# Where the sums of squares of eight RMS norms are taken: GpSimd's additions, or accumulating matmuls of TensorE

## The chip, the cores and the metric

The kernel runs on one core of one Trainium2 chip. The metric is the device time of one execution in microseconds (us). A core has TensorE (PE in the profile; its weight loads are listed apart, as PEld), VectorE (DVE), ScalarE (ACT), GpSimd (POOL) and the queue SP, from which most DMAs are issued. Matmuls write to PSUM, the other operands lie in SBUF.

## The reference, cut to what matters

Two layers work on 512 latent tokens and 256 context tokens of 1024 channels. Each layer has four RMS norms over all channels: before the token mixer, on its output, before the MLP, and on the MLP's output. The last layer needs only the latent rows from its mixer output on.

```
def rms_norm(x, g):
    xf = x.astype(jnp.float32)
    y = xf * lax.rsqrt(jnp.mean(xf * xf, axis=-1, keepdims=True) + NORM_EPS)
    return (y * g.astype(jnp.float32)).astype(x.dtype)
...
    for l in range(DEPTH):
...
        h = rms_norm(x, g_pre_mix[l]) * (1.0 + sc1) + sh1
        y, yc = token_mixer(h, hc, p, rope_hd, rope_mla, not last)
        x = x + gt1 * rms_norm(y, g_post_mix[l])
        h = rms_norm(x, g_pre_mlp[l]) * (1.0 + sc2) + sh2
        x = x + gt2 * rms_norm(sq_relu_mlp(h, w_mlp1[l], w_mlp2[l]), g_post_mlp[l])
```

## The kernel before

Activations lie transposed: 128 channels on the partitions, tokens along the free dimension, so the 1024 channels are 8 tiles (`KT`) of 128x768 fp32, or 128x512 where only the latent rows count. Each engine has a program of its own, written out by hand in the order in which it runs; the engines are held together by semaphores alone. There is no scheduler: what stands behind a waiting instruction in an engine's program waits too.

A norm is called by its layer `l` and by `which`, 0 to 3 in the order of the reference, and its number is n = 4l + which. Each goes through the same steps:

- ScalarE squares the tiles one by one (`squares`, line 616; in the output projection, norm 1, the squares come right out of PSUM at line 857, behind the copy of line 856) into `sq[:, 0..7]`.
- The eight squares are added into `sq[:, 0]`: by GpSimd (`sum_squares`, line 493, seven additions, each of which waits for its square) in norms 0, 2 and 3, and by VectorE (`add_square`, line 904) in norm 1.
- TensorE's `ssq` waits for the last addition and sums over the 128 partitions: one matmul for each block of 128 tokens, with the squares as weights and one column of ones moving (6 matmuls for 768 tokens, 4 for 512). An fp32 matmul stands as two rows, called passes here, in the trace: 12 or 8.
- ScalarE takes the root (line 620), VectorE the reciprocal (line 912), and `ssq` spreads the result over the partitions with 128x128 matmuls into `rs` in PSUM.
- VectorE multiplies: `post` (lines 957 and 959, norms 1 and 3, which update `xT` tile by tile and so feed the squares of the next norm) or `normed_parts` (lines 934 and 941, norms 0 and 2, which feed the next projection).

Around it TensorE's program is: at the kernel's start two of four `modulate` groups (rows of the modulation weights, 32-column weights and 512 moving columns), then norm 0, the other two groups, `mod_columns` (matmuls with 2 moving columns) and the input projection. From there on the layer runs through attention, the recurrent scan, the output projection, norm 1, 22 matmuls of `keep_clock` (15 in the last layer; each 512 columns wide, into an unused bank, result not read), norm 2, the MLP, one modulation group of the next layer, norm 3. The second layer begins with three more modulation groups, each of which waits for its four weight slabs from DRAM, then `mod_columns`, norm 0 and its projection.

GpSimd's program has the additions between `splits`, in which it divides fp32 weight slabs into two parts for the products (lines 471 and 474); a split frees its slab for the next DMA.

Of the kernel before, what the change touches and what calls it, by code (L numbers as in the profile page):

```python
# [20 lines left out]
ACT = mybir.ActivationFunctionType  # L21
# [4 lines left out]
ds = bass.ds  # L26

P = 128
DM = 1024
KT = DM // P  # L30
LAT = 512
CTX = 256
TOK = LAT + CTX
NBL, NBC = LAT // P, CTX // P
NB = NBL + NBC
DEPTH = 2
NZ = 20
NMOD = 48
SLOTS = 4
# [68 lines left out]
def backbone(nc, xT_d, cT_d, pcol_d, constf_d, constm_d, rope_d, wmask_d, wmod_d, win_d, wout_d, w1_d, w2_d,  # L108
             uq_d, ukv_d, w2a2_d, g2_d, ln_d, smask_d, out_d):
    with ExitStack() as ctx:  # L110
# [6 lines left out]
        def sem(name):  # L117
            return ctx.enter_context(nc.semaphore(name))
# [4 lines left out]
        zT, slab, work = flat[:, 0:F_SLAB], flat[:, F_SLAB:F_WORK], flat[:, F_WORK:FLAT]  # L123
# [14 lines left out]
        ps = ctx.enter_context(nc.psum_tensor("ps", [P, 4096], F32))  # L138
# [7 lines left out]
        ident, ones, bd = (kf[:, k * P:(k + 1) * P] for k in (K_ID, K_ONES, K_BD))  # L146
# [45 lines left out]
        yT = zv[:, 0:KT, :]  # L192
        sq = zv[:, KT:2 * KT, :]

        NS, RS = 3400, 2560
        rs = ps[:, RS:RS + TOK]
        rcol = small[:, 80:80 + NB]

# [61 lines left out]
        s_eps = sem("s_eps")  # L260
        s_sq = sem("s_sq")
        s_ssq = sem("s_ssq")
        s_acc = sem("s_acc")
        s_rec = sem("s_rec")
        s_rs = sem("s_rs")
# [5 lines left out]
        s_ev = sem("s_ev")  # L271
# [80 lines left out]
        SQ = 3 * KT  # L352
# [103 lines left out]
        def _(pool):  # L456
# [30 lines left out]

            def sum_squares(l, which):

                t = TOK if which == 0 or l < DEPTH - 1 else LAT  # L490
                for k in range(1, KT):
                    pool.wait_ge(s_sq, SQ * l + max(which - 1, 0) * KT + k + 1)
                    ins = pool.tensor_tensor(sq[:, 0, 0:t], sq[:, 0, 0:t], sq[:, k, 0:t], ALU.add)  # L493
                    if k < KT - 1:
                        ch.link(ins)
                ins.then_inc(s_acc, 1)

            for l in range(DEPTH):

                sum_squares(l, 0)  # L500
                splits(NZ // SLOTS, 1, F_IN[l], TILES * l)
                pool.memset(vD[:, 0, :], 0.0)
                pool.memset(vD[:, 5, :], 0.0).then_inc(s_pads, 1)
# [81 lines left out]

                pool.wait_ge(s_rout, 2 * (l + 1))
                splits(KT // SLOTS, 1, F_OUT[l], TILES * l + T_OUT)
                sum_squares(l, 2)
                splits(FFG, 4, F_MLP[l], TILES * l + T_MLP, FFG * (2 * KT - 2) * l)
                sum_squares(l, 3)  # L590

# [2 lines left out]
        def _(act):  # L594
            nc_ = nc.scalar
# [36 lines left out]
            for l in range(DEPTH):  # L632
# [219 lines left out]
                with act.Fori(0, KT // SLOTS) as i:  # L852
                    for q in range(SLOTS):
                        act.wait_ge(s_tile[q], 1 + i + (TILES * l + T_OUT + 1))
                        src = ps[:, (q % 2) * 1024:(q % 2) * 1024 + t]
                        nc_.activation(zT[:, ds(i * (SLOTS * TOK) + q * TOK, t)], src, ACT.Copy)
                        nc_.activation(zT[:, ds(i * (SLOTS * TOK) + (KT + q) * TOK, t)], src, ACT.Square).then_inc(s_ev, 1)
                root(4 * l + 1, nbk)
                squares(l, 2, xv)
                root(4 * l + 2, nbk)  # L860
# [20 lines left out]
        def _(dve):  # L881
# [18 lines left out]

            def add_square(l, k, t):

                dve.wait_ge(s_ev, 1 + 60 * l + NZ + k + 1)
                ins = V.tensor_tensor(sq[:, 0, 0:t], sq[:, 0, 0:t], sq[:, k, 0:t], ALU.add)
                if k < KT - 1:
                    ch.link(ins)
                else:
                    ins.then_inc(s_acc, 1)
# [43 lines left out]
            def post(l, which):  # L952

                t = TOK if l < DEPTH - 1 else LAT
                inverse_root(4 * l + which, t)
                for k in range(KT):
                    ch.link(V.tensor_tensor(yT[:, k, 0:t], yT[:, k, 0:t], rs[:, 0:t], ALU.mult))  # L957
                    for s, a, b in segs(l, True):
                        ins = V.scalar_tensor_tensor(out=xv[:, k, a:b], in0=yT[:, k, a:b],  # L959
                                                     scalar=gains[:, l, which, k, s:s + 1],  # L960
                                                     in1=xv[:, k, a:b], op0=ALU.mult, op1=ALU.add)
                    ins.then_inc(s_xup, 1)

            for l in range(DEPTH):
# [284 lines left out]
                    V.tensor_tensor(o_lo[:, f, 0:t], ps[:, (f % 2) * 1024:(f % 2) * 1024 + t], o_hi[:, f, 0:t],  # L1249
                                    ALU.subtract).then_inc(s_otl, 1)  # L1250

                for k in range(1, KT):
                    add_square(l, k, t)
                post(l, 1)
                before_mlp(l)

# [22 lines left out]
        def _(pe):  # L1279
            def mm(out, lhsT, rhs, start=True, stop=True):  # L1280
                return pe.matmul(out, lhsT, rhs, start=start, stop=stop)  # L1281
# [20 lines left out]
                        ins = mm(out, w2, hi[:, k, a:b], False, k == KT - 1)  # L1302
                return ins

            def ssq(l, which):

                n = 4 * l + which
                nb = NB if which == 0 or l < DEPTH - 1 else NBL
                pe.wait_ge(s_acc, n + 1)
                for b in range(nb):  # L1310
                    ins = mm(ps[:, NS + b:NS + b + 1], sq[:, 0, b * P:(b + 1) * P], ones[:, 0:1])
                ins.then_inc(s_ssq, 1)
                pe.wait_ge(s_rec, n + 1)
                for b in range(nb):
                    ins = mm(ps[:, RS + b * P:RS + (b + 1) * P], rcol[:, b:b + 1].to_broadcast([P, P]), ident)
                ins.then_inc(s_rs, 1)

            def keep_clock(o, n):

                for _ in range(n):  # L1320
                    mm(ps[:, o:o + 512], ident, kf[:, 0:512])
# [32 lines left out]
            for l in range(DEPTH):  # L1354
# [484 lines left out]
                        product(o_hi, o_lo, (q % 2) * 1024, q, i + fills[0], t).then_inc(s_tile[q], 1)  # L1839
                fills[0] += KT // SLOTS  # L1840
                ssq(l, 1)
                keep_clock(0, 22 if l < DEPTH - 1 else 15)
                ssq(l, 2)

                with pe.Fori(0, FFG) as i:
                    for k in range(KT):
# [135 lines left out]
```

## Time and profile before

| what | value |
|---|---|
| median of 3 runs | 2626.95 us (2624.87 to 2628.62) |
| the profiled execution's own time | 2628.45 us |
| its span, first to last instruction | 2626.7 us |
| PE busy | 2367.7 us (90%) |
| DVE / ACT / POOL busy | 1061.3 (40%) / 681.9 (26%) / 807.5 us (31%) |
| additions of line 493 (POOL) | 42, 76.8 us busy |
| mean granted TensorE clock | 0.937 of full speed |

Times in the rows below are us from the span's start. 1.75 us of the execution lie outside its span. The granted clock is a share of 2.4 GHz: 1.00 is 2.4 GHz, 0.50 is 1.2 GHz, and a value between is the mean over a stretch in which it changed. One matmul of the program is two rows of the trace where both operands are plain fp32.

### The profile page before, as it was taken

The numbers are of one execution on the slowest core, as the hardware profiler recorded it, in microseconds if no ns is written. First come the engines' busy times: TensorE is split into PE (matmuls) and PEld (weight loads), VectorE is DVE, ScalarE is ACT, GpSimd is POOL, SyncE is SP. The second block draws the span as 40 slices with busy tenths as digits, with TensorE's granted clock in tenths as the row PEclk, the third lists the DMA queues.
The fourth block names the chain that finished last, engine by engine and source line by source line (L and its number), as shares of the span: only waits on it lengthen the run. The fifth ranks groups of instructions, "written<-read, shape, count | busy, mean of one in ns | idle before, by whom it ended". The sixth has DMA issues, their size and how long they took to land.

```text
span 2626.7 us, 45927 instructions
## 1 busy us (share of the span) xinstructions
PE 2367.7 (90%) x19150; PEld 1927.5 (73%) x19150; DVE 1061.3 (40%) x1647; ACT 681.9 (26%) x1129; POOL 807.5 (31%) x562
## 2 busy tenths in 40 slices
PE   5998899887889799999999699888997988999997
PEld 3888466666868488888888478756675976688885
DVE  2000554546562651413232420256437563733443
ACT  3001344452221221111111220134443122312221
POOL 2431333003213323322232544133203204544443
PEclk8998999987999799999999699899988899999998
DMA  6120022100012012211211422002210012233331
GB/s 237 57 101 24 1 96 83 45 21 2 4 36 63 16 57 61 61 63 64 64 61 59 152 64 102 17 13 84 96 53 2 3 35 64 69 94 93 96 96 64
DMA packets 45403, 162.40 MB, mean 62 GB/s; under 512 B 5504, under 2 KB 5504, under 8 KB 45024
## 3 DMA queue, kind: packets, MB, share of 16 engines
q1 hardware_dynamic: 44480, 157.89, 18.1%
q0 software_dynamic: 800, 2.69, 0.3%
q8 instruction: 99, 1.62, 0.3%
q14 instruction: 24, 0.20, 0.0%
HBM read 158.46 MB, written 2.10 MB: 61 GB/s over the span
## 4 chain that ended last, share of the span: by engine, by line
PE 78%; DVE 12%; ACT 4%; issue 3%; DMA 1%; POOL 1%; SPq 0%; ACTq 0%; POOLq 0%; DVEq 0%
PE ps L1281 75%; PE ps L1509 2%; DVE small L1046 1%; DVE part_h L941 1%; DVE hT L934 1%; DVE xT L959 1%; POOL flat L493 1%; DVE flat L1265 1%; DMA flat<-wmod_dram 1%; DVE flat L1021 1%; DVE flat L1018 1%; ACT flat L725 1%; DVE flat L957 1%; PE ps L1767 0%; ACT flat L661 0%
## 5 line engine op out<-in xcount | busy, mean ns | idle before, releaser
L1281 PE MATMUL ps<-part_hi,wparts 128*128 128x512 f32 (+1 forms) x3072 | 813.2, 352 | 24.2 <-DVE part_h L941 8.1
L1281 PE MATMUL ps<-flat 64*64 64x32 f32 (+9 forms) x8728 | 611.5, 266 | 92.1 <-ACT flat L725 31.8
L1281 PEld LDWEIGHTS ps<-flat 64*64 64x64 f32 (+3 forms) x8728 | 485.2, 156 | 216.3 <-issue 113.6
L1281 PEld LDWEIGHTS ps<-part_hi,wparts 128*128 128x128 f32 x3072 | 543.6, 190 | 113.0 <-DVE part_h L941 14.6
L474 POOL TENSOR_TENSOR wparts<-flat,wparts 128x1024 fp32r<-128x1024 f32 x184 | 440.5, 2394 | 544.8 <-ACT wparts L870 539.0
L1281 PE MATMUL ps<-part_h,wparts 128*128 128x512 f32 (+1 forms) x1344 | 474.5, 353 | 0.0
L1281 PE MATMUL ps<-part_mlp,wparts 128*128 128x512 f32 (+1 forms) x1536 | 417.8, 359 | 11.3 <-DVE part_h L941 11.3
L1281 PE MATMUL ps<-part_lo,wparts 128*128 128x512 f32 x960 | 340.7, 355 | 0.0
L1281 PEld LDWEIGHTS ps<-part_mlp,wparts 128*128 128x128 f32 x1536 | 275.6, 191 | 59.8 <-DVE part_h L941 10.8
L870 ACT ACTIVATE wparts<-flat 128x1024 fp32r<-128x1024 f32 x112 | 118.8, 1061 | 704.3 <-PE ps L1281 704.3
L1281 PEld LDWEIGHTS ps<-part_h,wparts 128*128 128x128 f32 x1344 | 257.7, 192 | 32.1 <-issue 0.2
L1265 DVE TENSOR_TENSOR flat<-flat 128x768 f32<-128x768 f32 (+1 forms) x64 | 160.2, 2503 | 213.8 <-ACT flat L874 213.5
L471 POOL CAST wparts<-flat 128x1024 fp32r<-128x1024 f32 x72 | 74.8, 1039 | 414.7 <-PE ps L1281 176.1
L1281 PEld LDWEIGHTS ps<-part_lo,wparts 128*128 128x128 f32 x960 | 181.9, 189 | 24.9
L1272 DVE TENSOR_TENSOR flat<-flat,ps 128x768 f32<-128x768 f32 (+1 forms) x64 | 52.5, 820 | 359.8 <-PE ps L1281 359.8
L994 DVE RECIPROCAL small<-small 128x48 f32<-128x48 f32 x2 | 0.9, 452 | 349.7 <-ACT small L664 349.7
L1281 PE MATMUL ps<-kf 128*128 128x512 f32 x226 | 107.2, 632 | 3.8 <-ACT flat L799 3.8
L1046 DVE TENSOR_REDUCE small<-ps 128x1 f32<-128x768 f32 (+1 forms) x88 | 71.4, 812 | 93.8 <-PE ps L1281 93.3
L493 POOL TENSOR_TENSOR flat<-flat 128x768 f32<-128x768 f32 (+1 forms) x42 | 76.8, 1830 | 90.1 <-ACT flat L616 88.3
L657 ACT ACTIVATE flat<-ps 128x768 f32<-128x768 f32 (+1 forms) x40 | 30.8, 770 | 281.4 <-PE ps L1281 281.4
L1281 PE MATMUL ps<-kf,flat 128*128 128x2 f32 (+1 forms) x372 | 71.6, 326 | 33.5 <-POOL flat L493 17.7
L713 ACT ACTIVATE flat<-ps,small 128x768 f32<-128x768 f32 (+1 forms) x88 | 69.0, 784 | 120.6 <-DVE small L1046 115.2
(199 smaller groups left out, 2157.3 us busy)
## 6 DMA issues: line engine op xcount, KB each, us to landing
flat<-w_dram SPq DMA_DIRECT2D x128, 512.0 KB, 3.5
flat<-wmod_dram SPq DMA_DIRECT2D x94, 512.0 KB, 5.1
flat<-win_dram SPq DMA_DIRECT2D x40, 512.0 KB, 3.6
flat<-wout_dram SPq DMA_DIRECT2D x16, 512.0 KB, 3.9
xT<-xT_dram SPq DMA_DIRECT2D x8, 384.0 KB, 6.3
flat<-rope_dram SPq DMA_DIRECT2D x2, 1024.0 KB, 5.6
out_dram<-xT SPq DMA_DIRECT2D x8, 256.0 KB, 2.0
flat<-wmask_dram SPq DMA_DIRECT2D x2, 768.0 KB, 7.0
```

The source lines that it names most:

```text
L471: ch.link(pool.tensor_copy(whi[q % 2], src))
L474: pool.tensor_tensor(wlo[q % 2], src, whi[q % 2], ALU.subtract).then_inc(s_used[q], 1)
L493: ins = pool.tensor_tensor(sq[:, 0, 0:t], sq[:, 0, 0:t], sq[:, k, 0:t], ALU.add)
L657: nc_.activation(zv[:, tile, 0:t], ps[:, (q % 2) * 1024:(q % 2) * 1024 + t], ACT.Copy).then_inc(s_ev, 1)
L713: nc_.activation(prob[:, h % 2, 0:w], src, ACT.Exp, bias=small[:, h:h + 1], accum_out=small[:, 16 + h:17 + h]).then_inc(s_P, 1)
L725: nc_.activation(probT[:, h % 2, 0:w], ps[:, 2048:2048 + w], ACT.Copy).then_inc(s_pta, 1)
L870: nc_.activation(whi[q % 2], slab[:, q * SLAB:(q + 1) * SLAB], ACT.Copy).then_inc(s_whi, 1)
L1046: ins = V.tensor_reduce(nm, src, AX.X, ALU.max, negate=True)
L1265: ch.link(V.tensor_tensor(raw, raw, raw, ALU.mult))
L1272: V.tensor_tensor(yT[:, k, 0:t], yT[:, k, 0:t], ps[:, o:o + t], ALU.add).then_inc(s_ev2, 1)
L1281: return pe.matmul(out, lhsT, rhs, start=start, stop=stop)
L1509: ins = pe.transpose(ps[:, c:c + P], prob[:, h % 2, b * P:(b + 1) * P], ident)
```

## The change

In norms 0 and 2 no engine adds squares any more: TensorE's `ssq` runs its matmuls over all eight tiles, waits for each square as it comes, and accumulates in PSUM, in a bank of its own (2048). In norms 1 and 3 the adding engine (VectorE, GpSimd) still adds tiles 0 to 6, and TensorE accumulates that sum and the last tile. The block of 22 (15) `keep_clock` matmuls ahead of norm 2 is gone; in its place one stands behind each of the first seven tiles of norm 2. In the output projection ScalarE squares before it copies, with a semaphore of its own.

```
-        NS, RS = 3400, 2560
+        NS, RS = 2048, 2560
...
             def sum_squares(l, which):
-                t = TOK if which == 0 or l < DEPTH - 1 else LAT
-                for k in range(1, KT):
+                t = TOK if l < DEPTH - 1 else LAT
+                for k in range(1, KT - 1):
                     pool.wait_ge(s_sq, SQ * l + max(which - 1, 0) * KT + k + 1)
                     ins = pool.tensor_tensor(sq[:, 0, 0:t], sq[:, 0, 0:t], sq[:, k, 0:t], ALU.add)
...
-                sum_squares(l, 0)
                 splits(NZ // SLOTS, 1, F_IN[l], TILES * l)
...
                 splits(KT // SLOTS, 1, F_OUT[l], TILES * l + T_OUT)
-                sum_squares(l, 2)
                 splits(FFG, 4, F_MLP[l], TILES * l + T_MLP, FFG * (2 * KT - 2) * l)
...
-                        nc_.activation(zT[:, ds(i * (SLOTS * TOK) + q * TOK, t)], src, ACT.Copy)
-                        nc_.activation(zT[:, ds(i * (SLOTS * TOK) + (KT + q) * TOK, t)], src, ACT.Square).then_inc(s_ev, 1)
+                        nc_.activation(zT[:, ds(i * (SLOTS * TOK) + (KT + q) * TOK, t)], src, ACT.Square).then_inc(s_osq, 1)
+                        nc_.activation(zT[:, ds(i * (SLOTS * TOK) + q * TOK, t)], src, ACT.Copy).then_inc(s_ev, 1)
...
-                for k in range(1, KT):
+                for k in range(1, KT - 1):
                     add_square(l, k, t)
+                dve.wait_ge(s_ev, 1 + 60 * l + NZ + KT)
                 post(l, 1)
...
-            def ssq(l, which):
+            def ssq(l, which, fill=0):
...
-                pe.wait_ge(s_acc, n + 1)
-                for b in range(nb):
-                    ins = mm(ps[:, NS + b:NS + b + 1], sq[:, 0, b * P:(b + 1) * P], ones[:, 0:1])
+                for k in range(KT) if which in (0, 2) else (0, KT - 1):
+                    if which in (0, 2):
+                        pe.wait_ge(s_sq, SQ * l + which // 2 * KT + k + 1)
+                    elif k == 0:
+                        pe.wait_ge(s_acc, 2 * l + (which + 1) // 2)
+                    elif which == 1:
+                        pe.wait_ge(s_osq, KT * (l + 1))
+                    else:
+                        pe.wait_ge(s_sq, SQ * (l + 1))
+                    for b in range(nb):
+                        ins = mm(ps[:, NS + b:NS + b + 1], sq[:, k, b * P:(b + 1) * P], ones[:, 0:1],
+                                 k == 0 and b == 0, k == KT - 1 and b == nb - 1)
+                    if k < KT - 1:
+                        keep_clock(0, fill)
                 ins.then_inc(s_ssq, 1)
...
                 ssq(l, 1)
-                keep_clock(0, 22 if l < DEPTH - 1 else 15)
-                ssq(l, 2)
+                ssq(l, 2, 1)
```

How this stands in TensorE's program at three places; `kf,flat 128x1` are the sums of squares, `kf,small 128x128` the spreading of the reciprocals, `flat,silu 32x512` the modulation groups, `pick,hT 128x2` the `mod_columns`, `kf 128x512` the `keep_clock` matmuls. First the kernel's start, norm 0 of layer 0, as a difference:

```order
L1281 MATMUL ps<-flat,silu 32x512 x16
-L1281 MATMUL ps<-kf,flat 128x1 x6
+L1281 MATMUL ps<-kf,flat 128x1 x48
L1281 MATMUL ps<-kf,small 128x128 x6
L1281 MATMUL ps<-flat,silu 32x512 x10
```

Nothing has changed places; between the second and the third modulation group there are 48 matmuls in place of 6. Next the stretch between layer 0's output projection and its MLP, before:

```order
L1281 MATMUL ps<-kf,flat 128x1 x6
L1281 MATMUL ps<-kf,small 128x128 x6
L1281 MATMUL ps<-kf 128x512 x22
L1281 MATMUL ps<-kf,flat 128x1 x6
L1281 MATMUL ps<-kf,small 128x128 x6
```

and of the change (the pair of rows is there seven times, of which two stand here):

```order
L1281 MATMUL ps<-kf,flat 128x1 x12
L1281 MATMUL ps<-kf,small 128x128 x6
L1281 MATMUL ps<-kf,flat 128x1 x6
L1281 MATMUL ps<-kf 128x512
L1281 MATMUL ps<-kf,flat 128x1 x6
L1281 MATMUL ps<-kf 128x512
...
L1281 MATMUL ps<-kf,flat 128x1 x6
L1281 MATMUL ps<-kf,small 128x128 x6
```

The 22 wide matmuls, which stood ahead of the wait for the sum, are now 7, and each stands behind the wait for a square. Last the start of layer 1, behind its last product of the MLP, of the change:

```order
L1281 MATMUL ps<-flat,silu 32x512 x8
L1281 MATMUL ps<-kf,flat 128x1 x12
L1281 MATMUL ps<-kf,small 128x128 x6
L1281 MATMUL ps<-flat,silu 32x512 x24
L1281 MATMUL ps<-pick,hT 128x2 x16
L1281 MATMUL ps<-kf,flat 128x1 x48
L1281 MATMUL ps<-kf,small 128x128 x6
L1281 MATMUL ps<-kf 128x512 x3
```

Before, the x12 (norm 3 of layer 0) and the x48 (norm 0 of layer 1) were x6 each; all 48 stand behind the last modulation group and `mod_columns`.

## Rows read from the trace of the kernel before

**Rows 1.** The page: the chain that ended last, shares of the span by engine.

```profile
PE 78%; DVE 12%; ACT 4%; issue 3%; DMA 1%; POOL 1%; SPq 0%; ACTq 0%; POOLq 0%; DVEq 0%
```

**Rows 2.** Timeline, kernel's start: start, duration, engine, line, operation, count, [idle before <-releaser].

```profile
13.95 5.97 ACT L616 ACTIVATE flat<-xT 128x768 f32<-128x768 f32 x8 [8.54 <-DMA xT<-xT_dram]
...
24.22 1.92 PE L1281 MATMUL ps<-flat,silu 128*32 128x512 f32 x16 [1.42 <-DMA flat<-wmod_dram]
...
28.79 2.13 PE L1281 MATMUL ps<-kf,flat 128*128 128x1 f32 x12 [2.65 <-POOL flat L493]
```

**Rows 3.** Windows: stretch, length, busy of PE, PEld, DVE, ACT, POOL, clock, DMA.

```profile
28.00:31.00 3.00, 2.13 (x12) 2.05 (x12) 0.00 (x0) 0.14 (x2) 0.74 (x1) 0.74 1.03 411
...
1676.00:1680.00 4.00, 4.00 (x20) 4.00 (x21) 0.00 (x0) 0.00 (x0) 0.00 (x0) 0.50 0.00 0
```

**Rows 4.** Timeline and chain: passes of few columns, at three places.

```profile
864.20 1.41 PEld L1281 LDWEIGHTS ps<-kf,flat 128*128 128x128 f32 x12 [2.96 <-DVE flat L904]
...
1671.89 15.52 PE L1281 MATMUL ps<-kf,flat 128*128 128x2 f32 x72 [3.01 <-ACT flat L661]
...
623.70 40.23 PE ps L1281 x984
```

**Rows 5.** Timeline, layer 0 from the output projection's end to norm 2.

```profile
861.58 0.81 ACT L856 ACTIVATE flat<-ps 128x768 f32 x1 [6.82 <-PE ps L1281]
...
866.28 2.93 PE L1281 MATMUL ps<-kf,small 128*128 128x128 f32 x12 [0.58 <-DVE small L912]
...
869.00 19.12 PE L1281 MATMUL ps<-kf 128*128 128x512 f32 x44
...
870.24 1.15 DVE L959 SCALAR_TENSOR_TENSOR xT<-flat,gain,xT 128x512 f32<-128x512 f32 x2
...
871.42 0.84 ACT L616 ACTIVATE flat<-xT 128x768 f32<-128x768 f32 x1 [5.42 <-DVE xT L959]
...
872.29 1.15 DVE L959 SCALAR_TENSOR_TENSOR xT<-flat,gain,xT 128x512 f32<-128x512 f32 x2
...
874.34 2.69 DVE L959 SCALAR_TENSOR_TENSOR xT<-flat,gain,xT 128x512 f32<-128x512 f32 x2
...
897.88 2.72 PE L1281 MATMUL ps<-kf,flat 128*128 128x1 f32 x12 [9.75 <-POOL flat L493]
```

**Rows 6.** Windows: the MLP's first product of layer 0, columns as in rows 3.

```profile
914.00:916.00 2.00, 1.65 (x3) 0.84 (x3) 2.00 (x5) 1.01 (x3) 0.00 (x0) 0.50 0.00 0
```

**Rows 7.** Timeline, PE at the start of layer 1.

```profile
1491.56 3.64 PE L1281 MATMUL ps<-flat,silu 128*32 128x512 f32 x16 [7.88 <-DMA flat<-wmod_dram]
...
1495.96 6.99 PE L1281 MATMUL ps<-pick,hT 128*128 128x2 f32 x32 [0.77 <-ACT hT L637]
...
1502.81 2.70 PE L1281 MATMUL ps<-kf,flat 128*128 128x1 f32 x12
...
1506.45 2.93 PE L1281 MATMUL ps<-kf,small 128*128 128x128 f32 x12 [0.94 <-DVE small L912]
```

**Rows 8.** Timeline, layer 1 from the output projection's end to the MLP.

```profile
2223.52 1.24 PE L1281 MATMUL ps<-kf,flat 128*128 128x1 f32 x8 [2.06 <-DVE flat L904]
...
2228.05 0.34 PEld L1281 LDWEIGHTS ps<-kf 128*128 128x128 f32 x1 [0.52 <-issue]
...
2228.94 0.63 ACT L616 ACTIVATE flat<-xT 128x512 f32<-128x512 f32 x1 [3.88 <-DVE xT L959]
...
2242.61 1.05 PE L1281 MATMUL ps<-kf,flat 128*128 128x1 f32 x8 [0.45 <-POOL flat L493]
...
2247.46 2.44 DVE L941 SCALAR_TENSOR_TENSOR part_h<-hT,modT,part_mlp 128x512 fp32r<-128x512 f32 x1
...
2250.49 0.74 DVE L941 SCALAR_TENSOR_TENSOR part_h<-hT,modT,part_mlp 128x512 fp32r<-128x512 f32 x1
```

**Rows 9.** Timeline, the kernel's end.

```profile
2599.03 8.14 POOL L493 TENSOR_TENSOR flat<-flat 128x512 f32<-128x512 f32 x6
...
2609.16 1.18 PE L1281 MATMUL ps<-kf,flat 128*128 128x1 f32 x8 [2.84 <-POOL flat L493]
```

More of the change, by code:

```diff
@@ L262, in backbone @@
         s_ssq = sem("s_ssq")
+        s_osq = sem("s_osq")
         s_acc = sem("s_acc")
@@ L488, in sum_squares @@
             def sum_squares(l, which):
-                t = TOK if which == 0 or l < DEPTH - 1 else LAT
-                for k in range(1, KT):
+                t = TOK if l < DEPTH - 1 else LAT
+                for k in range(1, KT - 1):
                     pool.wait_ge(s_sq, SQ * l + max(which - 1, 0) * KT + k + 1)
                     ins = pool.tensor_tensor(sq[:, 0, 0:t], sq[:, 0, 0:t], sq[:, k, 0:t], ALU.add)
-                    if k < KT - 1:
+                    if k < KT - 2:
                         ch.link(ins)
@@ L901, in add_square @@
             def add_square(l, k, t):
-                dve.wait_ge(s_ev, 1 + 60 * l + NZ + k + 1)
+                dve.wait_ge(s_osq, KT * l + k + 1)
                 ins = V.tensor_tensor(sq[:, 0, 0:t], sq[:, 0, 0:t], sq[:, k, 0:t], ALU.add)
-                if k < KT - 1:
+                if k < KT - 2:
                     ch.link(ins)
```

## The prediction

> **What bounds the kernel now.** I read the chain first: 78% of what ended last is TensorE [rows 1], so whatever is added to TensorE's program where it runs without a gap is paid in full, and GpSimd's additions cost only where TensorE waits for them. I then went through the eight norms in the timeline, to see for each what TensorE does just before the sum and what it waits for, and last through the windows for the granted clock, since the new matmuls come in two prices.
>
> In norm 0 of layer 0 the squares are done at 19.92, the second modulation group at 26.14, and TensorE stands idle for 2.65 us until GpSimd's last addition [rows 2]. In norm 2 of layer 0 VectorE's update of a tile takes 1.15 us while GpSimd is quiet and 2.69 while it adds; tiles come 2.05 us apart at first, and TensorE waits 9.75 us for the last addition [rows 5]. So the additions do hold up the chain. At the start of layer 1 they do not: the modulation groups wait for slabs from DRAM (7.88 us before the last), and norm 0's sum follows `mod_columns` without a gap [rows 7].
>
> **The price of a new matmul.** Each is two passes. At 2.4 GHz twelve weight loads of such a sum take 1.41 us, 0.1175 a pass. The layer's other thin matmuls, 72 passes with 2 columns or 1 (they too accumulate squares), take 15.52 us, 0.2156 a pass [rows 4], and in the midst of them the granted clock is 0.50 although TensorE is busy for 4.00 of 4.00 us [rows 3]: 1.2 GHz, so a run of thin passes did not raise the clock there, for 15 us. Nor does it hold it: in norm 0 of layer 0 the last wide matmul ends at 26.14, and in 28 to 31 the mean clock is 0.74 with thin passes in it [rows 2, 3]; (0.74 - 0.50) / 0.50 of 3 us is 1.44, so the clock fell at 29.4. I take 0.2156 wherever no wide matmul ran shortly before, and 0.1175 up to such a fall. Bounds from the rows: 0.1175 throughout above; below, the 64-row matmuls of the scan, 984 passes in 40.23 us, 0.041 each [rows 4]. I take neither, since they differ in clock or in form from what is added, while the 72 are the same form.
>
> **Part by part.** Six sums, in order of time.
>
> Norm 0 of layer 0: 96 passes in place of 12. They start at 26.14, 2.65 us earlier. To 29.4 that is 3.3 / 0.1175 = 28 passes; the other 68 at 0.2156 are 14.7 us, so the end is 44.1 instead of 30.92 (28.79 + 2.13): +13.2. Everything behind it on TensorE (spreading, two modulation groups, `mod_columns`, the projection) follows without another wait, so this is paid in full. Ends: all at 2.4 GHz +6.6, all at 1.2 GHz +15.9.
>
> Norms 1 and 2 of layer 0. The square before the copy and the missing seventh addition: the first six matmuls of norm 1 start as the projection ends (about 861.4, just ahead of the copy that waits for it) and take 1.41; the square is done at 861.58 + 0.81 = 862.39, under that cover; six more take 1.41, to 864.2, against 865.6: -1.4. (Were the square later than the cover, it would set the time itself.) The copy, now behind the square, is done at about 863.2, well before VectorE needs it. The first square of norm 2 then ends at 871.42 + 0.84 - 1.4 = 870.9 [rows 5]. GpSimd is quiet now, so squares come 2.05 us apart. TensorE has for each tile 12 thin passes and one `keep_clock` of two wide ones: at 1.2 GHz 2.59 + 2 x 0.86 = 4.31 (a wide pass starts 0.34 + 0.52 us after the one before [rows 8]), at 2.4 GHz 1.41 + 2 x 0.435 = 2.28 (19.12 us for 44 [rows 5]). Either is more than 2.05: TensorE becomes the bound of this norm. It enters the norm after the spreading matmuls and some 3 us of waiting that the 22 `keep_clock` matmuls used to fill; those 22 were all at 2.4 GHz because they came without a gap. I take 1.2 GHz: even the MLP's first product, three 512-column passes in 2 us, stayed at 0.50 [rows 6], and here the wide part is 1.72 of each 4.31 us. So 870.9 + 7 x 4.31 + 2.59 = 903.7 against 897.88 + 2.72 = 900.6: +3.1, with norm 1's gain in it. The other end, 2.4 GHz: 888.4, -12.2. GpSimd's first two splits for the MLP run while the output projection ends; their slabs and buffers are free by then, so they hide under it and under norm 1.
>
> Norm 3 of layer 0: TensorE's side gains under 1 us, but the modulation groups behind it wait for DRAM [rows 7]: 0. Without that wait it would be -0.9. GpSimd's release of VectorE here is hidden by the same wait.
>
> Norm 0 of layer 1: 96 passes directly behind `mod_columns`, in TensorE's order behind the last group although all squares are ready: 96 x 0.2156 = 20.7 from 1502.81. The spreading starts 0.67 after the last load (864.20 + 1.41 to 866.28 in [rows 4, 5]), at 1524.1 instead of 1506.45 [rows 7]: +17.7. Nothing covers it; GpSimd's splits for the projection are early. At 2.4 GHz it would be +8.2.
>
> Norms 1 and 2 of layer 1, 512 tokens: the same -1.4 (the sum started at 2223.52), so the first square ends at 2228.94 + 0.63 - 1.4 = 2228.2. A tile is 8 x 0.2156 + 1.72 = 3.45; 2228.2 + 7 x 3.45 + 1.72 = 2254.1 against 2242.61 + 1.05 = 2243.66: +10.4. GpSimd's splits no longer fall on VectorE's first `part_h` step, which took 2.44 instead of 0.74 [rows 8]: -1.7. Together +8.7. At 2.4 GHz (0.94 + 0.87 a tile): -3.5.
>
> Norm 3 of layer 1: GpSimd's sixth addition ends at 2607.17 (2599.03 + 8.14); two groups of 8 passes, 1.9 us, end at 2609.1 instead of 2610.3 [rows 9]: -1.2.
>
> Sum: 13.2 + 3.1 + 0 + 17.7 + 8.7 - 1.2 = +41.5. On the profiled execution's 2628.45 that is 2669.9; that execution is 1.5 us above the median of its runs, so I predict 2668.
>
> **A rule that gives another result.** The kernel keeps TensorE busy without a break in both norms 0. The Trainium skill, "TensorE: Matmul & The Clock Gate", section "Why this matters for your kernels", says in effect that a TensorE kept busy gets its full clock. By that rule the sum would be rival 2's; the windows at 1676 to 1680, fully busy at 0.50, speak against it.
>
> **Rivals.**
> 1. The fill does its work: one `keep_clock` per tile holds 2.4 GHz in the norms 2. For it: those two wide passes are as wide as the 22 that held it. Against: [rows 6], and the wait ahead of the first tile. Held in layer 0 alone: 41.5 - 15.3 = +26.2, 2653; in layer 1 alone, - 12.2, 2656; in both +14.0, 2641.
> 2. Full clock in thin passes too: 6.6 - 12.2 + 8.2 - 3.5 - 1.2 = -2.1, 2625, no change. Against: [rows 3].
> 3. Faster: passes overlap and are cheap, because the only thing in them that takes time, the weight load, runs ahead of the one before. The place is all six sums; at 0.041 a pass and with squares 2.05 (1.4 in layer 1) apart as the bound, norm 0 of layer 0 gives -0.9, norm 0 of layer 1 +0.9, layer 0's norms 1 and 2 -15, layer 1's -7.3, the end -1.2: -23.5, 2603. It decides only with the full clock and a pass under about 0.10 us, where the sum passes -0.2%. Against: 0.1175 and 0.2156 are already rows of pipelined runs [rows 4].
> 4. Slower still: norm 0 of layer 0 wholly at 1.2 GHz (+2.7) and `mod_columns` behind it at layer 1's 6.99 us [rows 7]: 2674.
>
> **Chances.** My forecast 0.70; rival 1 0.19 (one norm 0.13, both 0.06); rival 2 0.05; rival 3 0.03; rival 4 0.03. The range 2647 to 2677 takes in the forecast, rival 4, and rival 1 in one norm; left out are both norms and rivals 2 and 3, 0.14. About 0.2%, 5 us, can be told from no change here: slower 0.92 (forecast, rivals 1 and 4), no change 0.05 (rival 2), faster 0.03 (rival 3).
>
> **What would show it.** Right: 96 passes at 0.21 to 0.22 us and a clock of 0.50 from some 30 us on, and again for 20 us behind `mod_columns`; no wait of TensorE for GpSimd in the norms 2, but ScalarE's squares long done while TensorE still sums; line 959 never above 1.2 us in layer 0. Wrong: a clock of 1.00 in a norm 2, which puts its sum's end before 890 plus the shift; or passes under 0.12 us in a norm 0. Either moves the total by 8 to 15 us; only both together undo the loss.

## The result and the profile after

The changed kernel takes 2665.39 us (median of 4 runs, 2664.03 to 2671.42) against 2626.94 us for the kernel before (2624.87 to 2628.62): a ratio of 1.0151, interval 1.0134 to 1.0169. It is slower by 38.5 us, where the prediction said 41. The profiled execution spans 2663.2 us, 36.5 more than before.

The profile page's chain of what ended last, shares of the span by engine, shows what was exchanged. GpSimd's 1% is gone, VectorE has one point less, TensorE two more [rows 1]:

```profile
PE 80%; DVE 11%; ACT 4%; issue 3%; DMA 1%; SPq 0%; POOL 0%; ACTq 0%; POOLq 0%; DVEq 0%
```

The timeline of the changed kernel in layer 0, with norm 0, norms 1 and 2, the last square and VectorE's next steps (start, duration, engine, line, operation, count, idle time and its releaser):

```profile
25.82 18.36 PE L1281 MATMUL ps<-kf,flat 128*128 128x1 f32 x96
44.76 2.93 PE L1281 MATMUL ps<-kf,small 128*128 128x128 f32 x12 [0.58 <-DVE small L911]
...
875.04 2.74 PE L1281 MATMUL ps<-kf,flat 128*128 128x1 f32 x24
878.43 2.93 PE L1281 MATMUL ps<-kf,small 128*128 128x128 f32 x12 [0.65 <-DVE small L911]
...
884.46 2.17 PE L1281 MATMUL ps<-kf,flat 128*128 128x1 f32 x12 [3.10 <-ACT flat L615]
...
886.48 1.15 DVE L958 SCALAR_TENSOR_TENSOR xT<-flat,gain,xT 128x512 f32<-128x512 f32 x2
...
888.34 2.56 PE L1281 MATMUL ps<-kf,flat 128*128 128x1 f32 x12
890.76 2.05 PE L1281 MATMUL ps<-kf 128*128 128x512 f32 x2
892.60 2.56 PE L1281 MATMUL ps<-kf,flat 128*128 128x1 f32 x12
...
897.90 0.84 ACT L615 ACTIVATE flat<-xT 128x768 f32<-128x768 f32 x1 [1.20 <-DVE xT L958]
...
913.94 2.56 PE L1281 MATMUL ps<-kf,flat 128*128 128x1 f32 x12
917.08 2.93 PE L1281 MATMUL ps<-kf,small 128*128 128x128 f32 x12 [0.58 <-DVE small L911]
```

Norm 0's 96 passes stand in one row of 18.36 us, and the spreading matmuls behind them start at 44.76; before, twelve passes followed a wait for GpSimd at 28.79 [rows 2]. In norm 2 no step waits for GpSimd any more, and VectorE's update stays at 1.15 us where it rose to 2.69 [rows 5]. But TensorE is late instead: the eighth square is made at 898.74 (897.90 + 0.84), and its sum starts 15.2 us later. From 888.34 on a tile takes 4.26 us (892.60 - 888.34) while the squares come 2.05 us apart.

The same timeline in layer 1: the picks (`mod_columns`), norm 0, VectorE ahead of the MLP, and the last norm.

```profile
1510.31 4.42 PE L1281 MATMUL ps<-pick,hT 128*128 128x2 f32 x32 [0.76 <-ACT hT L636]
1514.59 20.62 PE L1281 MATMUL ps<-kf,flat 128*128 128x1 f32 x96
1535.86 2.93 PE L1281 MATMUL ps<-kf,small 128*128 128x128 f32 x12 [0.65 <-DVE small L911]
...
2287.70 0.75 DVE L940 SCALAR_TENSOR_TENSOR part_h<-hT,modT,part_mlp 128x512 fp32r<-128x512 f32 x1
...
2645.81 1.95 PE L1281 MATMUL ps<-kf,flat 128*128 128x1 f32 x16 [0.92 <-POOL flat L494]
2648.39 1.16 PE L1281 MATMUL ps<-kf,small 128*128 128x128 f32 x8 [0.64 <-DVE small L911]
```

Here 96 passes take 20.62 us, 0.2148 each; before, twelve took 2.70 at this place [rows 7]. VectorE's first `part_h` step has fallen from 2.44 to 0.75 us [rows 8].

The windows of the changed kernel (stretch, length, busy of PE, PEld, DVE, ACT, POOL, clock, DMA share, GB/s) give the clock in both norms 0 and both norms 2:

```profile
26.00:28.00 2.00, 2.00 (x20) 2.00 (x20) 0.00 (x0) 1.84 (x2) 0.00 (x0) 1.00 1.02 410
28.00:31.00 3.00, 3.00 (x17) 3.00 (x18) 0.00 (x0) 0.00 (x0) 0.00 (x0) 0.56 1.03 408
34.00:42.00 8.00, 8.00 (x39) 8.00 (x39) 0.00 (x0) 0.00 (x0) 4.13 (x3) 0.50 0.70 276
888.00:916.60 28.60, 28.50 (x97) 21.87 (x95) 9.69 (x15) 4.79 (x7) 0.00 (x0) 0.50 0.00 1
1515.00:1535.00 20.00, 20.00 (x95) 20.00 (x95) 3.14 (x3) 0.00 (x0) 5.34 (x3) 0.50 0.25 85
2259.00:2283.00 24.00, 24.00 (x72) 16.77 (x72) 7.49 (x11) 3.83 (x7) 0.00 (x0) 0.50 0.00 1
```

TensorE is busy without a gap in 1515 to 1535, and the clock is 1.2 GHz throughout. In norm 0 of layer 0 it starts at 2.4 GHz and falls soon after 28.

**Where the 36.5 us come from.** The starts of the spreading matmuls in each of the eight norms, and of layer 1's picks, cut the span into ten stretches. The prediction's terms fall into them as follows: norm 1's gain ends at norm 1's spreading, and the gain on `part_h` lies behind norm 2 of layer 1. The last column is the difference in a second profiled execution of the same changed kernel, from the experiments below.

| stretch, up to | predicted | before | after | difference | second execution |
|---|---|---|---|---|---|
| norm 0, layer 0 | +13.2 | 31.51 | 44.76 | +13.25 | +14.44 |
| norm 1, layer 0 | -1.4 | 834.77 | 833.67 | -1.10 | -3.37 |
| norm 2, layer 0 | +4.5 | 34.90 | 38.65 | +3.75 | +3.75 |
| norm 3, layer 0 | 0 | 563.17 | 562.21 | -0.96 | -0.96 |
| picks, layer 1 | 0 | 31.61 | 31.02 | -0.59 | -1.25 |
| norm 0, layer 1 | +17.7 | 10.49 | 25.55 | +15.06 | +17.63 |
| norm 1, layer 1 | -1.4 | 718.87 | 717.75 | -1.12 | +3.84 |
| norm 2, layer 1 | +11.8 | 18.91 | 30.44 | +11.53 | +11.58 |
| norm 3, layer 1 | -2.9 | 366.74 | 364.34 | -2.40 | -2.42 |
| end | 0 | 15.73 | 14.81 | -0.92 | -0.94 |
| sum | +41.5 | 2626.7 | 2663.2 | +36.5 | +42.3 |

The two long stretches, up to the norms 1, move by several us from one execution to the next; the others repeat to the tenth, except at the kernel's start and at that of layer 1. So the differences of the two long ones do not show what norm 1 gained. That is read at the place itself: from the last pass of the output projection to the spreading it took 4.83 us in layer 0 and 3.87 in layer 1 before, and 3.22 and 2.47 in the changed kernel, 3.23 and 2.47 in its second execution.

### The profile page after: what moved, and what is told of

Its sections match the earlier page's. It is cut to its first block, busy times and chain, and to the rows that moved or that the text cites. A ratio compares the mean times of both kernels' runs of the same rounds, so it can differ in the third digit from the quotient of the medians.

```text
span 2663.2 us, 46481 instructions
## 1 busy us (share of the span) xinstructions
PE 2418.9 (91%) x19452; PEld 1987.2 (75%) x19452; DVE 1022.5 (38%) x1645; ACT 681.9 (26%) x1129; POOL 755.4 (28%) x532
## 3 DMA queue, kind: packets, MB, share of 16 engines
q0 software_dynamic: 800, 2.69, 0.3%
## 4 chain that ended last, share of the span: by engine, by line
PE 80%; DVE 11%; ACT 4%; issue 3%; DMA 1%; SPq 0%; POOL 0%; ACTq 0%; POOLq 0%; DVEq 0%
PE ps L1281 77%; PE ps L1520 2%; DMA flat<-wmod_dram 1%; DVE small L1045 1%; DVE part_h L940 1%; DVE hT L933 1%; DVE flat L1265 1%; DVE flat L1020 1%; DVE flat L1017 1%; ACT flat L724 1%; PE ps L1778 0%; ACT flat L660 0%; DVE flat L1016 0%; DVE part_lo L1248 0%; DVE xT L958 0%
## 5 line engine op out<-in xcount | busy, mean ns | idle before, releaser
L1281 PEld LDWEIGHTS ps<-kf,flat 128*128 128x128 f32 x720 | 142.3, 302 | 36.7 <-issue 15.6
L1281 PE MATMUL ps<-kf,flat 128*128 128x1 f32 (+1 forms) x720 | 139.7, 327 | 17.2 <-ACT flat L660 6.0
L1281 PE MATMUL ps<-kf 128*128 128x512 f32 x180 | 101.6, 712 | 3.8 <-ACT flat L798 3.8
```

## The experiments

The theory behind the prediction, A below: each pass of one column costs about 0.215 us at 1.2 GHz, and the sums of such passes do not raise the clock to 2.4 GHz, so the price is paid wherever TensorE has nothing to wait for. The rivals: full clock in the norms 2 or everywhere, and prices that depend on something else than the passes.

**Norm 0 put back to GpSimd's additions.** (The changed kernel otherwise.)

```
-                for k in range(1, KT - 1):
+                last = KT if which == 0 else KT - 1
+                for k in range(1, last):
...
+                sum_squares(l, 0)
                 splits(NZ // SLOTS, 1, F_IN[l], TILES * l)
...
-                for k in range(KT) if which in (0, 2) else (0, KT - 1):
+                ks = ((0,), (0, KT - 1), tuple(range(KT)), (0, KT - 1))[which]
+                for k in ks:
```

> Norm 0 of both layers as before (GpSimd's seven additions, one sum of 6 matmuls), all else as changed. Theory A (the loss is the new passes themselves, at about 0.215 us each where no wide matmul precedes them, wherever TensorE has nothing else to wait for): layer 0 gives back 13.2, layer 1 gives back 17.9 (20.62 against 2.70), together 31, so 2634 (2630 to 2638). Rival B (the passes are cheap and the loss is in the norms 2, where the block of wide matmuls went): at most 8 back, 2657 or more. Rival C (the clock stays low behind the long thin runs and costs more later): more than 35 back, under 2630.

Measured: 2635.98 us (10 runs, 2629.66 to 2642.69), ratio to before 1.0032, interval 1.0018 to 1.0047. That is 29.4 us less than the changed kernel. In its timeline both sums are twelve passes again:

```profile
29.03 2.50 PE L1283 MATMUL ps<-kf,flat 128*128 128x1 f32 x12 [2.66 <-POOL flat L495]
...
1503.14 2.70 PE L1283 MATMUL ps<-kf,flat 128*128 128x1 f32 x12
```

So norm 0 alone is about three quarters of the loss, as theory A has it, and the 29.4 us lie between what rival B (at most 8) and rival C (more than 35) asked for.

**Norm 2 put back.** GpSimd's additions, and the block of 22 (15) `keep_clock` matmuls ahead of the sum.

```
+                last = KT if which == 2 else KT - 1
+                for k in range(1, last):
...
+                sum_squares(l, 2)
                 splits(FFG, 4, F_MLP[l], TILES * l + T_MLP, FFG * (2 * KT - 2) * l)
...
-                ssq(l, 2, 1)
+                keep_clock(0, 22 if l < DEPTH - 1 else 15)
+                ssq(l, 2)
```

> Norm 2 of both layers as before (GpSimd's additions, the block of 22 or 15 wide matmuls ahead of the sum), all else as changed. Theory A: from the output projection's end to VectorE's first step for the MLP 44.7 us in layer 0 become 41.2, 34.9 in layer 1 become 22.9, and 1.7 are lost again where GpSimd's splits meet VectorE: 13.8 back, 2651.5 (2648 to 2655). Rival B (the loss is in the norms 2): 30 or more back, 2635 or less.

Measured: 2664.07 us (4 runs, 2662.87 to 2671.03), ratio 1.0143, interval 1.0116 to 1.0171. Neither theory had this. The norms 2 themselves did go back: their stretches are 34.41 and 18.72 us, as before the change (34.90 and 18.91). The time reappears in layer 0's MLP, 575.70 us up to norm 3 where the changed kernel has 562.21. There the timeline shows TensorE standing still three times, each time at the first matmul of a repeat of the MLP's loop, released by nothing that the profile shows ("issue"):

```profile
1066.30 0.77 PE L1283 MATMUL ps<-part_mlp,wparts 128*128 128x512 f32 x1 [3.27 <-issue]
...
1206.10 0.77 PE L1283 MATMUL ps<-part_mlp,wparts 128*128 128x512 f32 x1 [3.17 <-issue]
...
1345.54 0.58 PE L1283 MATMUL ps<-part_mlp,wparts 128*128 128x512 f32 x1 [2.75 <-issue]
```

The queue that fetches instructions, in the DMA view of the same stage (packets, MB, share), carries almost six times what it carries in the changed kernel:

```profile
q8 instruction: 34, 0.56, 0.4%
```

In the changed kernel the same stage reads:

```profile
q8 instruction: 6, 0.10, 0.1%
```

And behind each stall the clock has dipped, as the window around the first one shows:

```profile
1060.00:1070.00 10.00, 6.73 (x35) 5.85 (x34) 0.95 (x1) 0.00 (x0) 3.38 (x2) 0.83 0.30 98
```

Three stalls are 9.2 us of the 13.5. The clock is 0.83 in the ten us around each of the three; 0.17 of 10 us, three times, is 5.1 us, of which some 0.7 falls into the stalls themselves (0.93 over 1063 to 1066.3) and costs nothing more, so about 4.4 us are left for the 4.3 that are missing. That suggested that the loop's code, shifted by the edit, was fetched anew at each jump back. The packets of that queue fit this: from 1066 to 1484, the last three of the loop's four repeats, there are 26, and in the same three repeats of the changed kernel and of the kernel before there are none. The Trainium skill, "Runtime: NRT & Kernel Launch", section "Instruction fetch mechanics", states that an engine's code is refilled in blocks of 16 KiB, and that a taken branch to code outside what is held makes the engine wait for a DMA. The trace agrees with both: 0.56 MB in 34 packets is 16 KB each, and the waits stand at the jump back.

**The same, with the MLP's loop moved.** The 44 passes of 512 columns (30 in layer 1) became 100 (72) of 224 columns.

```
-            def keep_clock(o, n):
+            def keep_clock(o, n, w=512):
...
-                    mm(ps[:, o:o + 512], ident, kf[:, 0:512])
+                    mm(ps[:, o:o + w], ident, kf[:, 0:w])
...
-                keep_clock(0, 22 if l < DEPTH - 1 else 15)
+                keep_clock(0, 50 if l < DEPTH - 1 else 36, 224)
```

> The kernel with norm 2 put back, which took 2664.1 us where 2651.5 was expected; in its trace TensorE stands still for about 3 us in each of three repeats of layer 0's MLP loop, at the same place in the loop, released by nothing that the profile shows, and 34 packets of instructions are fetched in that stage where the changed kernel fetches 7. Here the 44 passes of 512 columns that fill the wait for GpSimd in layer 0 are 100 of 224 columns (72 in place of 30 in layer 1), of nearly the same time together, so that as many TensorE passes stand ahead of the MLP's loop as in the changed kernel. Theory P (the loop's code lay badly, and was fetched anew in each repeat): no stalls, about 7 packets in that stage, 2651 us, in 2647 to 2655. Theory G (GpSimd's additions in norm 2 slow the stage behind them): stalls and time stay, 2661 or more.

Measured: 2652.84 us (4 runs, 2652.49 to 2655.36), ratio 1.0104, interval 1.0089 to 1.0119: theory P. The stalls are gone from the list of TensorE's waits, the stage fetches 6 packets, none of them in the last three repeats, and the MLP's stretch is 561.81 us. The filling itself takes 20.13 us in place of 19.93, so it is not what gave the 11 us. Put back cleanly, then, norm 2 is worth 12.6 us of the change's loss (2665.39 - 2652.84): about what theory A had expected of the first try.

**No filling passes in norm 2.**

```
-                ssq(l, 2, 1)
+                ssq(l, 2)
```

> The changed kernel without the wide matmul behind each of the first seven tiles of norm 2. Theory A (the clock is 1.2 GHz in this norm with the fill and without, so the fill costs only its own 1.71 us a tile): 7 x 1.71 = 12 back in each layer, a tile then takes 2.57 or 1.71 us of TensorE, still above the 2.05 and 1.38 at which squares come: 2641.5 (2638 to 2645). Rival D (the fill holds the clock up at least in part, and without it the norm or the MLP's start is dearer): less than 12 back in all, 2654 or more, or slower than the changed kernel.

Measured: 2642.50 us (5 runs, 2641.54 to 2643.62), ratio 1.0055, interval 1.0038 to 1.0073. The sums of norm 2 in either layer are one unbroken row:

```profile
883.08 20.13 PE L1281 MATMUL ps<-kf,flat 128*128 128x1 f32 x96 [3.10 <-ACT flat L615]
...
2246.24 13.82 PE L1281 MATMUL ps<-kf,flat 128*128 128x1 f32 x64 [2.23 <-ACT flat L615]
```

The filling that was to hold the clock cost 22.9 us (2665.39 - 2642.50) and held nothing. Without it the stretch up to norm 2's spreading is 26.74 us in layer 0, shorter than before the change (34.90), and 18.58 in layer 1, as before (18.91). The sums are taken at 1.2 GHz all the same. What is left of the loss is norm 0's, less what the other norms gain.

**Four times the filling.** `ssq(l, 2, 4)`: eight passes of 512 columns between two tiles instead of two.

> Four wide matmuls behind each of the first seven tiles of norm 2 in place of one. If the clock stays at 1.2 GHz there, each layer pays 7 x 3 x 1.71 = 36 us more: 2737. If so much wide work does raise it to 2.4 GHz, a tile takes 1.41 + 8 x 0.435 = 4.9 us in layer 0 and 4.4 in layer 1, and the two norms cost 3 and 6 us more than with one: 2675, with a granted clock of 1.00 in them. Theory A as stated for the changed kernel (one fill is too little, the clock is what sets the price) expects the second; a third case, in which thin passes keep the clock down whatever stands between them, the first.

Measured: 2681.73 us (one run). The clock did rise, from the second tile on, as a window over the next tiles shows:

```profile
892.00:919.00 27.00, 27.00 (x110) 15.83 (x110) 3.94 (x6) 2.48 (x3) 0.00 (x0) 1.00 0.00 1
```

and the timeline, for the first tile's filling and for the second tile and its own:

```profile
884.79 6.22 PE L1281 MATMUL ps<-kf 128*128 128x512 f32 x8
890.85 1.40 PE L1281 MATMUL ps<-kf,flat 128*128 128x1 f32 x12
892.11 3.68 PE L1281 MATMUL ps<-kf 128*128 128x512 f32 x8
895.62 1.40 PE L1281 MATMUL ps<-kf,flat 128*128 128x1 f32 x12
```

Twelve passes then take 1.40 us, 0.117 each, the prediction's price at 2.4 GHz. But the filling costs more than the clock gives: a tile is 4.77 us (895.62 - 890.85) against 4.26, and the two stretches are 44.88 and 39.13 us against 38.65 and 30.44. Two passes a tile leave the clock at 0.50, eight bring it to 1.00, and both lose against none. The total is 6.7 us above the expected 2675. The stretches show 14.9 us more than the changed kernel where 9 were expected; the first tile's eight passes, still at 1.2 GHz for the most part, took 6.22 us instead of 3.68. Since the total is a single run, it is the stretches that carry this.

**Norm 0 put back and no filling.** Both edits above together.

> Norm 0 is summed by GpSimd as before, norms 1 to 3 by TensorE, with no filling passes in norm 2. Theory A (norm 0's 84 added passes on the path cost 29 us, the filling passes of norm 2 another 23, the sums themselves hide behind the squares): the 2635.98 us of the run with norm 0 put back, less the 22.9 us that leaving the filling passes out gave (2665.4 to 2642.5), so 2613 us, in 2608 to 2618, 0.5% faster than before. Rival B (without filling passes TensorE comes into the spread and the first product of the MLP at half its clock, and gives the gain back there): 2625 or more.

Measured: 2613.72 us (5 runs, 2611.11 to 2617.51), ratio 0.9952, interval 0.9939 to 0.9965: faster than before, by what theory A adds up; rival B's 2625 or more did not come. One clause of that theory is wrong, though: the sums do not quite hide. The window over norm 2 of layer 0 has TensorE busy throughout at 1.2 GHz,

```profile
875.00:895.00 20.00, 19.86 (x94) 19.78 (x93) 12.41 (x19) 6.00 (x8) 0.00 (x0) 0.50 0.00 1
```

so a tile takes 12 x 0.215 = 2.58 us there and not the 2.05 of the squares.

**Norm 2 summed by wide passes.** As the last, but each tile is added into PSUM by passes of 512 and 256 columns with the identity as weights; ScalarE copies the total once, and twelve (eight) thin passes follow.

```
-                ssq(l, 2, 1)
+                for k in range(KT):
+                    pe.wait_ge(s_sq, SQ * l + KT + k + 1)
+                    for a, b in ((0, LAT), (LAT, TOK)) if t == TOK else ((0, LAT),):
+                        ins = mm(ps[:, a:b], ident, sq[:, k, a:b], k == 0, k == KT - 1)
+                ins.then_inc(s_wide, 1)
+                pe.wait_ge(s_wcp, l + 1)
+                ssq(l, 2)
...
+                act.wait_ge(s_wide, l + 1)
+                nc_.activation(sq[:, 0, 0:t], ps[:, 0:t], ACT.Copy).then_inc(s_wcp, 1)
```

> As the run with norm 0 put back and no filling passes, but norm 2 is summed by 512-column and 256-column passes through the identity, whose sum over the tiles ScalarE copies once, and then by 12 thin passes (8 in the last layer). Theory A (only the thin passes cost, the clock is up or not by what TensorE does): a pass of 512 columns takes 0.43 us at 2.4 GHz and up to 0.9 at 1.2 GHz, four a tile are 1.3 to 2.6 us, within the 3 us or so in which VectorE and ScalarE make a tile's square; the copy adds about 1.2 us and the 12 thin passes 1.4 to 2.6 us behind it in layer 0: 2614 to 2620 us, 2 to 5 us above the run without the wide passes. Rival B (the higher clock gives more in the spread and the first products than the copy costs): 2609 or less.

Measured: 2605.90 us (4 runs, 2601.37 to 2611.61), ratio 0.9917, interval 0.9902 to 0.9932. It is the fastest of all, where theory A had it slower than the last one; rival B's number held. In its timeline TensorE waits for the squares again at the end, as it should:

```profile
869.35 9.74 PE L1287 MATMUL ps<-flat,kf 128*128 128x512 f32 x20 [3.10 <-ACT flat L619]
879.58 1.56 PE L1287 MATMUL ps<-flat,kf 128*128 128x512 f32 x4 [0.49 <-ACT flat L619]
...
883.67 1.56 PE L1287 MATMUL ps<-flat,kf 128*128 128x512 f32 x4 [0.49 <-ACT flat L619]
886.13 1.50 PE L1287 MATMUL ps<-kf,flat 128*128 128x1 f32 x12 [0.90 <-ACT flat L864]
```

and its windows over the same tiles show the clock rising within them:

```profile
871.00:875.00 4.00, 4.00 (x8) 2.29 (x7) 3.93 (x7) 1.59 (x3) 0.00 (x0) 0.53 0.00 0
876.00:885.00 9.00, 7.45 (x21) 3.28 (x19) 6.64 (x11) 3.37 (x4) 0.00 (x0) 1.00 0.01 2
```

The stretch up to norm 2's spreading is 24.32 us in layer 0 and 17.43 in layer 1, against 26.24 and 18.58 with thin passes: -3.1 us. It comes from the sums, which keep pace with the squares. The stretch behind, with the spreading and the first products, where rival B looked for the gain, is only 0.55 us shorter in layer 0 (561.67 against 562.22) and no shorter in layer 1 (364.35 against 364.31). So rival B's number came without its reason. The two profiled executions differ by 3.9 us and the medians by 7.8; where the rest of the medians' difference lies was not found.

**Norms 1 and 3 alone.** The kernel before, with the square ahead of the copy and only the last tile left to TensorE.

```
-                for k in range(1, KT):
+                last = KT if which in (0, 2) else KT - 1
+                for k in range(1, last):
...
-                pe.wait_ge(s_acc, n + 1)
-                for b in range(nb):
+                ks = ((0,), (0, KT - 1), (0,), (0, KT - 1))[which]
+                for k in ks:
```

> Norms 0 and 2 by GpSimd as before, with the order of before, and only the last tile of norms 1 and 3 left to TensorE, with the square ahead of the copy in the out-projection. Theory A (each of these takes a VectorE addition of 1.15 us or so from the path and adds 6 or 4 pairs of thin passes): -1.5 us in norm 1 of either layer, 0 in norm 3 of layer 0, where the wait for DRAM hides it, -1.2 us at the end: 2623 us, in 2621 to 2626, about 0.15% faster than before. Rival B (the thin passes eat what the addition gave): 2627 or more.

Measured: 2620.17 us (12 runs, 2614.11 to 2626.82), ratio 0.9975, interval 0.9964 to 0.9986. The sign is theory A's; the size, -6.7 us, is above the 4 expected, just outside the expected range, and the interval reaches from -3.7 to -9.5. Norm 1's sum runs without a wait behind the projection's last pass (before, TensorE stood idle for 2.96 us there, until VectorE's last addition [rows 4]):

```profile
861.42 2.74 PE L1284 MATMUL ps<-kf,flat 128*128 128x1 f32 x24
```

From the last product's end to the spreading, the four norms take 1.60, 0.97, 1.41 and 0.93 us less than before, 4.9 together. Layer 0's norm 3 is the 0.97, which theory A had put at 0; the stretch behind it, with the waits for DRAM, came out 1.02 longer (32.63 against 31.61). That leaves some 4 us located; the rest of the 6.7 is not.

**The sums of layer 1's norm 0 between the modulation groups.** The changed kernel, the same 96 passes, in another place of TensorE's order; ScalarE makes the squares of layer 1 in the groups that this needs (the first pair of lines).

```
-                    for n, (a, b) in enumerate(((0, 2), (2, 5), (5, 8), (8, 8))):
+                    for n, (a, b) in enumerate(((0, 3), (3, 6), (6, 8), (8, 8))):
...
                     for n in range(1, MOD_FIRST):
                         next_rows(n)
+                        for k in ((), (0, 1, 2), (3, 4, 5), (6,))[n]:
+                            tile_sum(k)
...
-                for k in range(KT) if which in (0, 2) else (0, KT - 1):
+                for k in range(KT - 1 if (l, which) == (1, 0) else 0, KT) if which in (0, 2) else (0, KT - 1):
```

> The changed kernel, but in layer 1 the sums of norm 0 stand between the modulation groups, where TensorE waits 8 us twice for DRAM: tiles 0 to 2 behind the second group, 3 to 5 behind the third, 6 behind the fourth, and only tile 7 behind the picks; ScalarE's squares are made in the order that this needs. The same 96 passes of one column. Theory A (a thin pass costs only where TensorE has nothing to wait for): 36 passes of 0.215 us are 7.7 us in waits of 8.1 and 8.3 us, so all but about 0 to 2 us of the 17.9 that this norm gained in layer 1 goes: 2648 us, in 2645 to 2652. Rival B (the squares come late there, or the passes hold the groups up): 2655 or more.

Measured: 2653.72 us (4 runs, 2647.07 to 2656.76), ratio 1.0103, interval 1.0075 to 1.0130. The timeline shows the thin passes in what were waits for DRAM:

```profile
1483.06 3.64 PE L1281 MATMUL ps<-flat,silu 128*32 128x512 f32 x16 [1.66 <-DMA flat<-wmod_dram]
1486.63 4.74 PE L1281 MATMUL ps<-kf,flat 128*128 128x1 f32 x36
1494.86 3.21 PE L1281 MATMUL ps<-flat,silu 128*32 128x512 f32 x16 [3.49 <-DMA flat<-wmod_dram]
1498.01 5.20 PE L1281 MATMUL ps<-kf,flat 128*128 128x1 f32 x36
1506.52 3.64 PE L1281 MATMUL ps<-flat,silu 128*32 128x512 f32 x16 [3.32 <-DMA flat<-wmod_dram]
1510.09 2.72 PE L1281 MATMUL ps<-kf,flat 128*128 128x1 f32 x12
```

From norm 3's spreading to norm 0's it takes 44.38 us, against 42.10 before the change, 56.57 in the changed kernel's first trace and 58.48 in its second: 72 passes cost nothing where a wait covers them. They were also cheaper there than the 0.215 us expected, 0.13 and 0.14 each (4.74 / 36 and 5.20 / 36), at granted clocks of 0.86 and 0.78 over the two rows; at the full 7.7 us they would still have ended before the next group's start. What is left of norm 0's price, 2.3 us, is tile 6, whose 12 passes had no wait to lie in and hold the picks up by 2.72 - 0.76 = 2.0 us. The total is 1.7 us above the expected range; against the changed kernel on the same chip, the next entry, it is 18.0 us less.

**The changed kernel once more.**

> The changed kernel itself, once more, beside the run with the sums in the waits, to see whether the full clock in the first modulation group and the picks at the start of layer 1 (1.93 us for 16 passes and 4.42 for 32, where the trace of before has 3.64 and 6.99) belongs to the kernel or to the one execution profiled. If to the kernel: 1.93 and about 4.4 again. If to the execution: other values, up to 3.64 and 6.99. 2665 us, in 2660 to 2670, either way.

Measured: 2671.76 us (4 runs, 2661.15 to 2675.38), ratio 1.0169, interval 1.0135 to 1.0203. The median is 1.8 us above the expected range of 2660 to 2670. The timeline at layer 1's start:

```profile
1482.93 1.92 PE L1281 MATMUL ps<-flat,silu 128*32 128x512 f32 x16 [1.79 <-DMA flat<-wmod_dram]
...
1508.57 6.99 PE L1281 MATMUL ps<-pick,hT 128*128 128x2 f32 x32 [0.76 <-ACT hT L636]
1515.42 20.62 PE L1281 MATMUL ps<-kf,flat 128*128 128x1 f32 x96
```

The picks are at 6.99 us again, so their 4.42 belonged to the one execution; the first group is at 1.92 in both.

## Why the prediction was right, and where it was not

**The price of a pass** held: 0.2148 us in norm 0 of layer 1, and 0.117 at full clock in the kernel with four times the filling. The 0.041 of rival 3 occurs in no sum.

**Norm 0 of layer 0** held: 18.36 us for the 96 passes against 18.0 predicted (44.1 - 26.14). The clock fell sooner than predicted: 0.56 over 28 to 31 puts the fall at 28.4 by the prediction's own arithmetic, not at 29.4. That costs 8 passes their better price, some 0.8 us; they started 0.3 us earlier than assumed. Rival 4's all-slow sum (20.7 us) did not come, nor did its slow `mod_columns` behind it (4.19 and 3.73 us in the two executions, 6.99 by the rival).

**Norm 0 of layer 1** held as a mechanism and in size: +17.63 in the execution with the picks at 1.2 GHz, as before the change; +15.06 where the picks happened to run partly at 2.4 GHz. The kernel with norm 0 put back and the one with the sums in the waits show it by the total. By the rule of the Trainium skill that the prediction weighed ("TensorE: Matmul & The Clock Gate", "Why this matters for your kernels"), these sums would have run at full clock; the trace disagrees, with 20.00 of 20.00 us busy at 0.50. Rival 2 falls with it.

**The norms 2** held: one `keep_clock` a tile did not hold the clock, and TensorE became the bound. The terms were +4.5 and +11.8 by stretch and measured +3.75 and +11.5. In layer 0 the first tile took 3.88 us (888.34 - 884.46) where 4.31 was assumed, because the clock was still partly up. The reason given for the 22 passes that did hold 2.4 GHz, that they came without a gap, is not borne out: in norm 2 of layer 0 TensorE was busy for 28.50 of 28.60 us at 0.50, and in the kernel with wide sums for 7.45 of 9.00 us at 1.00. Rival 1 falls: of the two fillings tried, two passes a tile did not meet its condition; eight did, and cost more than they brought.

**Norm 3 of layer 0** was mis-sized in a small way. Its gain was to vanish in the wait for DRAM; the two stretches it bears on came out 1.55 and 2.21 us shorter. The first modulation group behind it ran at 2.4 GHz in both executions (1.93 and 1.92 us for 3.64). What sets that clock was not told apart: it is 3.64 in the kernel before and in seven others, and 1.92 in two. In the kernel with norms 1 and 3 alone, where it is 3.64, the two stretches together are not shorter than before (595.4 against 594.8): there the gain did vanish.

**Norm 1** in either layer held: at the place itself it gained 1.6 and 1.4 us, where 1.4 was forecast.

**Norm 3 of layer 1** held but for 0.5 us: the end gained 1.2 (4.66 to 3.50 us from the last product to the spreading), as forecast, and the `part_h` step 1.7. But the spreading ahead of that step took 2.08 us at 1.2 GHz, behind sums at the same clock, instead of 1.66.

**The end** gained 0.9 us that no term had: the eight passes of the spreading took 1.16 us instead of 2.07, at the higher clock.

**The sum** is therefore 5.0 us off in the first execution: 2.6 from the picks, 1.55 around norm 3 of layer 0, 0.9 at the end, 0.75 and 0.3 in the norms 2, less 0.5 in norm 3 of layer 1 and 0.6 in the two stretches up to the norms 1, whose own movement is larger than that. In the second it is 0.8 off, with errors of up to 5 us that cancel; that closeness is luck. Some figures of the working are slightly off without changing it: at 2.4 GHz the norms 0 come to +6.5 and +8.3, not +6.6 and +8.2; rival 3's term for layer 1 is -7.0, not -7.3; and the 8 to 15 us of the prediction's last lines should begin at 6.6.

## What to carry to other kernels

A matmul with one moving column is not small: here it cost the time of its weight load (the loads filled 20.00 of 20.00 us in norm 0 of layer 1), twice for fp32, at half clock, and 96 of them were dearer than seven GpSimd additions that had a wait to lie in. In these kernels such sums paid only where TensorE would have waited anyway, or where the tiles were added by wide passes first; summing that way in norm 2 alone, with norms 1 and 3 as changed and norm 0 left to GpSimd, gave 0.8% over the kernel before. Filling passes have to be priced at the clock they really get: here two a tile cost 22.9 us and held nothing, and eight cost more than the clock returned.

## What the hardware showed that was not expected

- An edit ahead of a loop can slow the loop: three jumps back at 2.75 to 3.27 us each and 34 packets of code instead of 6, 13.5 us in all, and none of it once the same loop stood elsewhere in the program. Waits on "issue" at a repeat's first matmul, together with the packets of the instruction queue, are how it was told; without them the experiment would have read as if norm 2's sums cost nothing.
- Four wide passes every 2.05 us, with 0.49 us of waiting in each, ran at a granted clock of 1.00; twelve thin passes and two wide ones without any waiting ran at 0.50.
